# One decoder layer on one core: half of the attention copies on ScalarE, a gather without rows in the routing stage, own row numbers for the first three experts, first three weight units in another order

## The edit

In attention, blocks with an even number are copied by VectorE as before, blocks with an odd number by ScalarE, which makes them for piece i - 1 before the exponentials of piece i; each kind has its own semaphore. In the routing stage SyncE no longer waits for the stores of rows and outputs, nor for its own write of the blank table; GpSimd waits for these later, where it needs them. GpSimd issues one indirect gather into xg there whose row numbers are all out of bounds, so that it moves no rows. In the experts stage, each of the experts 0 to 2 has a column of its own for its row numbers; VectorE takes those of expert 1 earlier, waits for a small memset behind GpSimd's first gather, and then makes two low parts instead of three before the halves of xl. The keys for the table and the picks for expert 2 come after the fourth low part. TensorE makes the products of the first three units with wh for all three units first, and those with wl after them.

```diff
@@ -311,15 +311,31 @@
         PT_BEFORE = [sum(b + 1 for b, _ in HALVES[:i]) for i in range(len(HALVES) + 1)]
         MV = 16
 
-        def copy_probs(dve, i):
+        def copy_even_probs(dve, i):
 
             b, g = HALVES[i]
             for kt in range(b + 1):
                 j = PT_BEFORE[i] + kt
-                dve.wait_ge(pT_ready, j + 1)
-                if i >= 1:
-                    dve.wait_ge(o_ready, i)
-                dve.tensor_copy(pT[:, kt, :], banks[4 + j % 2][:, :]).then_inc(pT_taken, 1)
+                if j % 2 == 0:
+                    dve.wait_ge(pT_ready, j + 1)
+                    if i >= 1:
+                        dve.wait_ge(o_ready, i)
+                    dve.tensor_copy(pT[:, kt, :], banks[4][:, :]).then_inc(pT_even_taken, 1)
+
+        def copy_odd_probs(act, i):
+
+            b, g = HALVES[i]
+            for kt in range(b + 1):
+                j = PT_BEFORE[i] + kt
+                if j % 2 == 1:
+                    act.wait_ge(pT_ready, j + 1)
+                    if i >= 1:
+                        act.wait_ge(o_ready, i)
+                    act.activation(pT[:, kt, :], banks[5][:, :], ACT.Copy).then_inc(pT_odd_taken, 1)
+
+        def wait_for_copy(pe, j):
+
+            pe.wait_ge(pT_odd_taken if j % 2 else pT_even_taken, j // 2 + 1)
 
         def copy_outputs(act, i):
 
@@ -594,6 +610,8 @@
 
             for i, (b, g) in enumerate(HALVES):
                 n = (b + 1) * P
+                if i >= 1:
+                    copy_odd_probs(act, i - 1)
                 for h in range(4):
                     hh = 4 * g + h
                     act.wait_ge(bias_set, i + 1)
@@ -606,6 +624,7 @@
                     act.wait_ge(pa_ready, KD)
                     act.wait_ge(out_w_rest, 16)
                     out_weights_high(2)
+            copy_odd_probs(act, len(HALVES) - 1)
             act.wait_ge(pT_ready, PT_BEFORE[-1])
             out_weights_high(3)
             copy_outputs(act, len(HALVES) - 1)
...
@@ -778,9 +797,9 @@
                 dve.scalar_tensor_tensor(mx[:, b, 4 * g:4 * g + 4], mx[:, b, 4 * g:4 * g + 4], -1.0,
                                          qs[:, b, 4 * g:4 * g + 4], ALU.mult, ALU.mult).then_inc(bias_set, 1)
                 if i >= 1:
-                    copy_probs(dve, i - 1)
+                    copy_even_probs(dve, i - 1)
             normalise(dve, step, len(HALVES) - 1)
-            copy_probs(dve, len(HALVES) - 1)
+            copy_even_probs(dve, len(HALVES) - 1)
             def merged_lower(c):
                 dve.wait_ge(act_high_set, G + c + 1)
                 dve.tensor_tensor(merged_low[:, c, :], gaT[:, c, :], merged_high[:, c, :].bitcast(F32), ALU.subtract
...
@@ -987,7 +1006,7 @@
                 for kt in range(b + 1):
                     j = PT_BEFORE[i] + kt
                     if j >= 2:
-                        pe.wait_ge(pT_taken, j - 1)
+                        wait_for_copy(pe, j - 2)
 
                     for h in range(4):
                         last = pe.transpose(banks[4 + j % 2][:, h * P:(h + 1) * P],
@@ -996,7 +1015,7 @@
                 if i >= 2:
                     pe.wait_ge(o_taken, i - 1)
                 for kt in range(b + 1):
-                    pe.wait_ge(pT_taken, PT_BEFORE[i] + kt + 1)
+                    wait_for_copy(pe, PT_BEFORE[i] + kt)
                     last = pe.matmul(banks[6 + g][:, :], kv[:, kt, :], pT[:, kt, :], start=(kt == 0), stop=(kt == b))
                 last.then_inc(o_ready, 1)
...
@@ -1079,22 +1098,25 @@
         top_set, exp_set = sem("top_set"), sem("exp_set")
         routed_set, rank_ready = sem("routed_set"), sem("rank_ready")
         r_step = sem("r_step")
+        xg_zeroed = sem("xg_zeroed")
         block = ctx.enter_context(nc.Block())
 
         @block.sync
         def _(sp):
-            sp.wait_ge(rows_stored, 16 * NT)
-            sp.wait_ge(out_begun, 16 * NT)
             sp.wait_ge(table_blank, 1)
             sp.dma_start(slot_rows.rearrange("(p e) c -> p (e c)", p=P),
                          slot_tab[:, 0:NE, :].rearrange("p e c -> p (e c)")).then_inc(table_blank, 16)
-            sp.wait_ge(table_blank, 17)
 
         @block.gpsimd
         def _(pool):
             pool.memset(slot_tab[:, :, :], -1.0).then_inc(table_blank, 1)
-            pool.memset(xg[:, :], 0.0)
+            pool.memset(xg[:, :], 0.0).then_inc(xg_zeroed, 1)
             pool.memset(onesb[:, :], 1.0)
+            pool.wait_ge(table_blank, 1)
+            pool.wait_ge(xg_zeroed, 1)
+            pool.indirect_dma_start(out=xg[:, :], out_offset=None, in_=w_exp2[0],
+                                    in_offset=bass.IndirectOffsetOnAxis(ap=slot_tab[:, NE, 0:1].bitcast(U32), axis=0),
+                                    bounds_check=S - 1, oob_is_err=False).then_inc(primed, 16)
...
@@ -1279,12 +1303,17 @@
 
         @block.gpsimd
         def _(pool):
+            pool.wait_ge(primed, 16)
+            pool.wait_ge(rows_stored, 16 * NT)
             for e in range(2):
                 pool.wait_ge(slots_taken, e + 1)
                 if e:
                     pool.wait_ge(xT_ready, 2 * e)
-                gather(pool, row_in[:, 0:1]).then_inc(gathered, 16)
+                gather(pool, row_in[:, e:e + 1]).then_inc(gathered, 16)
+                if e == 0:
+                    pool.memset(turn_mark[:, :], 0.0).then_inc(gather_begun, 1)
             pool.wait_ge(keys_set, 3)
+            pool.wait_ge(table_blank, 17)
             for t in range(NT):
                 for k in range(TK):
                     pool.indirect_dma_start(out=slot_rows,
@@ -1293,11 +1322,12 @@
                                             oob_is_err=False).then_inc(table_written, 16)
             pool.wait_ge(slots_taken, 3)
             pool.wait_ge(xT_ready, 4)
-            gather(pool, row_in[:, 0:1]).then_inc(gathered, 16)
+            gather(pool, row_in[:, 2:3]).then_inc(gathered, 16)
             pool.wait_ge(table_written, 16 * NT * TK)
             pool.dma_start(slot_tab[:, 0:NE, :].rearrange("p e c -> p (e c)"),
                            slot_rows.rearrange("(p e) c -> p (e c)", p=P)).then_inc(y_free, 16)
             pool.wait_ge(y_free, 16)
+            pool.wait_ge(out_begun, 16 * NT)
             for e in range(1, NE):
                 if e + 2 <= NE:
                     pool.wait_ge(xT_ready, e * 2 + 4)
...
@@ -1384,7 +1414,7 @@
                 last.then_inc(pick_set, 1)
 
             def take_slots(e):
-                dve.tensor_scalar(row_in[:, :], banks[7][:, 0:1], BIG, None, ALU.add).then_inc(slots_taken, 1)
+                dve.tensor_scalar(row_in[:, e:e + 1], banks[7][:, 0:1], BIG, None, ALU.add).then_inc(slots_taken, 1)
 
             def split_low(e, i, turn0=False):
...
             select(sel_y, 0, sely_set)
             pick_tokens(0)
             dve.wait_ge(slots_ready, 1)
             take_slots(0)
             pick_tokens(1)
-            for i in range(AHEAD):
+            dve.wait_ge(slots_ready, 2)
+            take_slots(1)
+            dve.wait_ge(gather_begun, 1)
+            for i in range(2):
                 split_low(0, i, True)
-            dve.scalar_tensor_tensor(key[:, :, :], rk[:, :, 0:NE], float(NE),
-                                     tables["e_iota"].unsqueeze(1).to_broadcast([P, NT, NE]), ALU.mult, ALU.add
-                                     ).then_inc(keys_set, 1)
-            dve.wait_ge(keys_set, 1)
-            dve.tensor_tensor(hot[:, :, :, :], hot[:, :, :, :], key[:, :, :].unsqueeze(2).to_broadcast([P, NT, TK, NE]),
-                              ALU.mult).then_inc(keys_set, 1)
-            dve.wait_ge(keys_set, 2)
-            dve.tensor_reduce(choice_key[:, :, :], hot[:, :, :, :], AX.X, ALU.add).then_inc(slot_keys_summed, 1)
-            dve.wait_ge(slot_keys_summed, 1)
-            dve.tensor_copy(slot_of[:, :, :], choice_key[:, :, :]).then_inc(keys_set, 1)
-            dve.wait_ge(slots_ready, 2)
-            dve.wait_ge(gathered, 16)
-            take_slots(1)
             for half in range(2):
                 lower_half(xl, xh, half, xh_set, half + 1, xl_set)
-
-            pick_tokens(2)
-            for i in range(AHEAD, KD):
+            for i in range(2, KD):
                 split_low(0, i, True)
+                if i == AHEAD:
+                    table_keys()
+                    pick_tokens(2)
                 if i == 5:
-                    dve.wait_ge(gathered, 32)
                     dve.wait_ge(slots_ready, 3)
                     take_slots(2)
             for i in range(AHEAD - 1):
...
@@ -1520,13 +1552,30 @@
                 pe.matmul(bank, high, wl[:, w, cols], start=False, stop=False)
                 return pe.matmul(bank, low, wh[:, w, cols], start=False, stop=stop)
 
+            def first_units(n):
+
+                for k in range(n):
+                    pe.wait_ge(wh_set, k + 1)
+                    for c in range(4):
+                        cols = slice(512 * c, 512 * c + 512)
```

(40 more changed lines are left out.)

## The computation

```python
# sparse attention, blocks of 128 queries, 8 heads, one shared latent key/value of 128 columns
s = jnp.einsum('bqhc,bqkc->bhqk', qb, kv_sel) * scale
s = jnp.where(valid[:, None], s, -jnp.inf)
p = jax.nn.softmax(s, axis=-1)
o = jnp.einsum('bhqk,bqkc->bqhc', p, kv_sel)
...
# experts: softmax router with bias, top 4 of 32
logits = (xt @ w_router + b_router)
top_val, top_idx = lax.top_k(logits, TOP_K)
gates = jax.nn.softmax(top_val, axis=-1)
...
xb = x_pad[tok]                              # rows of the tokens that chose expert e
hb = xb @ w_exp1[e] + b_exp1[e]              # 1024 -> 2048
hg = jnp.minimum(hb[:, :D_EXPERT], 7.0)
hu = jnp.clip(hb[:, D_EXPERT:], -7.0, 7.0)
act = (hu + 1.0) * (hg * jax.nn.sigmoid(1.702 * hg))
y = act @ w_exp2[e] + b_exp2[e]              # 1024 -> 1024
return y * g[:, None]                        # added to the token's row of the output
```

## The kernel as it stood

| what | us |
|---|---|
| time, median of 3 (lowest to highest) | 1636.33 (1636.06 to 1636.98) |
| the profiled execution: its time | 1637.6 |
| its span | 1635.7 |
| PE busy in the span | 1553.7 (95%) |
| DVE / ACT busy in the span | 1296.6 / 991.7 |
| attention, 254.6 to 313.7 us: PE / DVE / ACT busy | 48.38 / 38.49 / 29.78 |
| end of routing to the first product, 416.0 to 441.3 us: PE busy | 6.28 |
| the 33.7 us after that: PE busy | 30.47 |
| 475 to 1635 us: PE busy | 1140.47 |

### Its profile

How to read it: one execution, slowest core, us unless ns; L and a number is a source line. 1 busy time by engine, 2 the same in 40 slices (tenths; PEclk the granted TensorE clock), 3 DMA queues, 4 the chain that set the end, 5 groups by cost and what they waited for, 6 DMA issues and landing times.

```text
span 1635.7 us, 20171 instructions
## 1 busy us (share of the span) xinstructions
PE 1553.7 (95%) x6859; PEld 1202.0 (73%) x6860; DVE 1296.6 (79%) x1215; ACT 991.7 (61%) x876; POOL 256.6 (16%) x129
## 2 busy tenths in 40 slices
PE   7999987998399999999999999999999999999995
PEld 4478875467377777777777777777777777777773
DVE  2586046463579999999999999999999999999993
ACT  3523334331267677767776777677767776777672
POOL 0024440200351111111111111111111111111111
PEclk9999999999599999999999999999999999999997
DMA  7113212113569999999999999999999999999990
GB/s 256 52 52 116 91 64 81 52 74 118 195 240 354 373 363 356 351 357 361 357 367 375 373 355 354 360 361 355 370 363 369 360 355 354 361 359 369 369 346 13
DMA packets 98820, 455.93 MB, mean 279 GB/s; under 512 B 15494, under 2 KB 18202, under 8 KB 65930
## 3 DMA queue, kind: packets, MB, share of 16 engines
q1 hardware_dynamic: 88890, 438.74, 70.6%
q0 software_dynamic: 9904, 16.86, 4.1%
HBM read 451.42 MB, written 21.41 MB: 289 GB/s over the span
## 4 chain that ended last, share of the span: by engine, by line
PE 71%; DMA 1%; DVE 1%; issue 0%; ACT 0%; POOL 0%; DVEq 0%; ACTq 0%; POOLq 0%
PE bank L1519 22%; PE bank L1521 22%; PE bank L1520 22%; PE bank L1502 3%; DMA xg<-xn_rows,row_in 1%; PE bank L1514 1%; PE bank L1509 1%; DVE wl L1393 0%; DVE xl L1399 0%; PE bank L1495 0%; ACT wh L1325 0%; POOL out_y L1216 0%; DVE hg L1410 0%; DVE sg L1426 0%; DVE hu L1415 0%
## 5 line engine op out<-in xcount | busy, mean ns | idle before, releaser
L1393 DVE TENSOR_TENSOR wl<-ring,wh 128x2048 fp32r<-128x2048 f32 x384 | 859.4, 2284 | 57.0 <-ACT wh L1325 57.0
L1325 ACT ACTIVATE wh<-ring 128x2048 fp32r<-128x2048 f32 x381 | 711.7, 1911 | 83.4 <-PE bank L1521 83.4
L1519 PE MATMUL bank<-wh,xh 128*128 128x512 f32 x1024 | 412.4, 403 | 1.4 <-DVE xl L1399 1.4
L1521 PE MATMUL bank<-wh,xl 128*128 128x512 f32 x1024 | 406.0, 396 | 0.0
L1520 PE MATMUL bank<-wl,xh 128*128 128x512 f32 x1024 | 405.6, 396 | 0.0
L1519 PEld LDWEIGHTS bank<-wh,xh 128*128 128x128 f32 x1024 | 193.1, 189 | 53.7 <-issue 7.9
L1521 PEld LDWEIGHTS bank<-wh,xl 128*128 128x128 f32 x1024 | 192.9, 188 | 47.5
L1520 PEld LDWEIGHTS bank<-wl,xh 128*128 128x128 f32 x1024 | 193.4, 189 | 44.7
L1519 PE MATMUL bank<-wh,ah 128*128 128x512 f32 x512 | 211.8, 414 | 0.1
L1521 PE MATMUL bank<-wh,al 128*128 128x512 f32 x512 | 202.9, 396 | 0.0
L1520 PE MATMUL bank<-wl,ah 128*128 128x512 f32 x512 | 202.9, 396 | 0.0
(11 more groups left out here) (249 smaller groups left out, 1559.4 us busy)
## 6 DMA issues: line engine op xcount, KB each, us to landing
ring<-in_w_exp SPq DMA_DIRECT2D x384, 1024.0 KB, 8.3
ring<-in_w_in SPq DMA_DIRECT2D x6, 2048.0 KB, 8.5
x_sb<-in_x SPq DMA_DIRECT2D x8, 512.0 KB, 4.2
ring<-in_w_out SPq DMA_DIRECT2D x2, 2048.0 KB, 8.8
ring<-in_w_proj_a SPq DMA_DIRECT2D x1, 2048.0 KB, 7.9
ring<-in_w_proj_b SPq DMA_DIRECT2D x1, 2048.0 KB, 7.6
xn_rows<-rows_sb SPq DMA_DIRECT2D x4, 512.0 KB, 2.6
out_y<-x_sb SPq DMA_DIRECT2D x4, 512.0 KB, 13.1
```

The costliest lines, as they stand in the source:

```text
L1325: act.activation(wh[:, w, :], ring[:, q, :], ACT.Copy).then_inc(wh_set, 1)
L1393: dve.tensor_tensor(wl[:, w, :], ring[:, q, :], wh[:, w, :].bitcast(F32), ALU.subtract).then_inc(wl_set, 1)
L1519: pe.matmul(bank, high, wh[:, w, cols], start=False, stop=False)
L1521: return pe.matmul(bank, low, wh[:, w, cols], start=False, stop=stop)
```

## Expected

TensorE was taken to set the pace over most of the span but to wait where the change acts, so savings there reach the end: 1636.3 - 12 + 3.5, about 1628 us, range 1622 to 1634 us.

## On the chip

The kernel needs nearly the same time, 0.41% less.

The kernel took 1629.78 us (median of 5 runs, 1628.36 to 1631.58) against 1636.98 us before (5 runs, 1636.06 to 1638.08). The ratio is 0.9959, with a 95% interval of 0.9947 to 0.997: 7.2 us, or 0.4%, faster. The forecast was 1628 us, a gain of 8 us.

What follows compares the result with a forecast made beforehand.

Steps and rivals of the forecast that it cites:

- The waits of SyncE: Routing block's end: without SyncE's waits for stores and table write, VectorE's 3.65 us idle shrinks to about 0.3, gaining 3.3 us.
- The first gather: Experts' start: issue about 1.1 us instead of 7.74, first product at 429.3 instead of 441.25 us; 12 us gained, including 3.3.
- What cures the long issue: Experts' start: with the gather primed and VectorE held back, it is issued at 420.4 us in about 1.1 us.
- The loss in attention: Attention: ScalarE's odd copies ahead of the exponentials delay the last group about 2.5 us, the one before 1.3; net 3.5 lost.
- The tail of attention: End of attention: the parallel copies on two engines give back under 1 us, within the net 3.5 us lost.
- The new order of the first units: Start of the experts: the units' new order adds no work and keeps the following splits just ahead of TensorE.
- The way to a slower kernel: First issue keeps 7.7 us, landing takes 7.5; 3 us gained, 4 lost in attention, near 1637.5 us; chance of slower 0.03.

## Looking back

### Why the prediction was right, and which terms were off

The main cause of the measured 7.2 us is at the experts' start. The first gather of an expert's rows used to be issued by GpSimd beside three large VectorE subtractions, and the change keeps VectorE off it. With the change the issue took 1.03 us in place of 7.74 us, and the first product came 11.8 us after the start of the experts block in place of 21.6 us. With two of the subtractions put back beside the gather, everything else of the change kept, the kernel took 1636.46 us, the time of the kernel before (ratio 0.9999, 0.999 to 1.0009). The rows were there 6.6 us later then: 4.2 us of that are the longer issue (5.21 against 1.03 us), and 2.4 us are a longer way from its end to the landing (5.6 against 3.2 us), with two weight loads issued ahead of it. So of the 11.8 us won ahead of the first product, this order alone is worth 6.5 us. The shorter routing block is another 2.0 us, and 3.4 us lie between three subtractions beside the issue, as in the kernel before, and two (21.6 against 18.2 us to the first product). Against this stand 6.4 us lost in attention, where half of the copies went to ScalarE: with all copies back on VectorE the kernel took 1624.37 us.

- *The waits of SyncE, 3.3 us.* SyncE's waits for stores kept the routing block open, and VectorE idle for 3.65 us. Forecast: only 0.3 us of that remains. Measured: 1.56 us remains, and the block is 2.0 us shorter. The term was too large because the empty gather took SyncE's place as the last to end the routing block; with it removed 0.57 us remained, a gain of 3.1 us. (The empty gather is the one without rows that GpSimd issues in the routing block.)
- *The first gather, 12 us with those waits.* Forecast: issue 4.1 us after the block's start, 1.1 us long, rows 5 us after its start, first product 13.0 us after the block's start. Measured: 4.03, 1.03, 4.24 and 11.8 us. The two stretches together gained 11.8 us. That this sum held is in part luck: the waits of SyncE gave 1.3 us less and the first product came 1.2 us sooner than forecast. That VectorE's subtractions would be what comes last was right: the second ended 10.5 us after the block's start (forecast 10.7), 2.3 us behind the landing. Too long was what comes behind it: the halves of xl and the start of the product took 1.25 us in place of some 2.3.
- *What cures the long issue.* The forecast named the empty gather and the held-back VectorE together and did not part them. The runs did: without the empty gather the first issue took 1.19 us and the kernel 1629.64 us; with it, but with two subtractions beside it, 5.21 us. It is keeping the subtractions off it that works, and their place in VectorE's order already does that here: the small memset behind the gather ended at 429.58 us, ahead of the row numbers of expert 1 at 430.36 us, for which VectorE waits first anyway. So VectorE's wait for that memset held nothing up; it was not taken out by itself. The Trainium skill, page "SBUF — State Buffer", section "Who interferes with whom", says that a VectorE instruction with two SBUF inputs contends with a GpSimd instruction that reads SBUF. These subtractions have two SBUF inputs and the gather reads its row numbers from SBUF; the trace agrees, with 5.21 against 1.03 us.
- *The loss in attention, 3.5 us: the term that was mis-sized, 6.4 us measured.* The wait was named rightly. ScalarE's second odd copy of a piece waits for a turned block, that for VectorE's even copy, and the next exponentials stand behind it. The last two groups of exponentials were forecast to fall back by 1.3 and 2.5 us, which the forecast added up. Measured were 1.34 and 1.88 us. With only the two odd blocks that come third or fourth in their piece moved back to VectorE both vanished, and the kernel took 1625.79 us. The forecast said that the exponentials pace this stage. In the trace of the kernel before, they filled 3.3 of the 8.26 us from piece to piece, and ScalarE stood idle 3.77 us of the rest until VectorE had the next bias; the loop ran over both engines. That VectorE's copies lay beneath the exponentials is right, so taking them away could not shorten it. The early pieces were called little and cost 0.9 us.
- *The tail of attention, part of the same term.* This step of the forecast failed: "the parallel copies at the end give back under 1 us". The tail cost 1.5 us. The longer waits of TensorE, 2.15 and 2.37 us, came ahead of a tail at a granted clock of 0.80, where eight matmuls took 4.82 in place of 3.60 us. Where these waits were 0.82 and 0.44 us, with the two odd blocks back on VectorE, the clock was 1.00 and the tail took 12.01 us, 0.2 us less than in the kernel before, so the parallel copies alone do give something back. The remaining 0.7 us came behind attention, between the next product and the routing block (96.92 against 96.19 us); the last 8 to 9 us of that had a granted clock of 0.56 against 0.70. With all copies back on VectorE this stretch took 96.19 us, with only those two back 96.49 us. How a later attention makes it longer stays open.
- *The new order of the first units* (for the first three, the products with wh ahead of those with wl). Forecast as neutral. From the first product to that of the second expert passed 30.3 us against 30.8 us. That is no more than this stretch varied between traces of the same code, 29.6 to 30.6 us. The order was not run by itself, nor were the row numbers' own columns.
- *The way to a slower kernel.* The forecast named as the strongest one that the first issue keeps its 7.7 us, as no effect of VectorE or of first use. It did not keep them, and the gather for the second expert was on time too: TensorE has no wait for it in the trace after.

The sum came out within 2 us of the measured median, 1628 against 1629.78 us. By the spans the gain was 6.0 us where about 8.5 was forecast, and the attention term, mis-sized by 2.9 us, accounts for that. The small differences left over, 0.5 and 0.4 us won behind the first product and 0.4 us lost ahead of all changed code, are within what these stretches vary by.

### What to carry to other kernels

Before an indirect DMA that the critical path waits for, keep large subtractions of two SBUF tiles off VectorE until the issue is over. A small instruction of GpSimd behind the issue makes a semaphore for that; here it held nothing up, as VectorE had to wait for something else anyway. When copies are shared out between two engines, look at what stands behind each copy in the engine's own program: give the second engine those whose data is ready while it idles, and leave with the first those that wait on the first. An instruction issued early to warm something up can hold its block open for longer than it saves, here 1.08 against 0.23 us; measure it alone.

### What the runs showed of the hardware

- The issue of one gather of 128 rows took 1.03 us alone, 5.21 us beside two subtractions of 128 x 2048 that ran back to back for 4.49 us, and 7.74 us beside three (6.68 us). Beside the two, it ended 0.90 us behind the end of the second.
- The small indirect writes of the table behaved otherwise. Their issue took 0.98 to 1.03 us alone. Five of them began beside subtractions that ran back to back; they took 1.90 to 3.06 us, and each ended while the next subtraction ran, 0.9 us behind that one's start. So these issues did get in between two subtractions, and why the gather did not stays open. From the timeline of the kernel after, where subtractions start at 447.05, 449.26, 451.53, 453.73, 455.94 and 458.20 us:

```profile
447.05 4.49 DVE L1423 TENSOR_TENSOR wl<-ring,wh 128x2048 fp32r<-128x2048 f32 x2 [3.88 <-ACT wh L1355]
447.14 3.06 POOL L1319 DMA_INDIRECT slot_rows<-pairs,slot_of  x1 [0.30 <-issue]
...
450.51 1.90 POOL L1319 DMA_INDIRECT slot_rows<-pairs,slot_of  x1 [0.30 <-issue]
...
451.53 8.96 DVE L1423 TENSOR_TENSOR wl<-ring,wh 128x2048 fp32r<-128x2048 f32 x4
...
452.71 1.96 POOL L1319 DMA_INDIRECT slot_rows<-pairs,slot_of  x1 [0.30 <-issue]
...
454.97 1.90 POOL L1319 DMA_INDIRECT slot_rows<-pairs,slot_of  x1 [0.30 <-issue]
```

- The rows landed 3.2 us after the issue's end with no weight load just ahead of them, and 5.6 us after it with two loads of 1 MB, the first issued 3.1 us ahead of that end.
- GpSimd stood idle 5.41 to 5.92 us between its last memset and the empty gather, while VectorE worked through the routing, although nothing it waits for in the program was that late. The experts block then began 2.2 to 2.4 us after that gather's end. Whether VectorE's small instructions held it up, or something of first use did that an idle GpSimd had already behind it in the kernel without the empty gather, stays open.
- Identical code ahead of the first exponential took 252.80 to 255.50 us over six traces, more than most single effects told of here.
